# Where the products that gather the sample's attention outputs stand on TensorE

## The chip, the cores and the metric

The kernel runs on one core of one Trainium2 chip. The metric is the device time of one execution in microseconds (us); lower is better. Shares and rows come from one profiled execution, and the time to compare with is the median of the runs without a profile.

## What is computed

One inference step of a decoder layer for a prompt of 512 tokens and for 8 samples with one new token each, which share the parameters. What matters here is the attention: eight query heads in two groups, with three branches (compressed blocks, selected blocks, a sliding window) whose outputs are weighted by gates and added.

```python
z = rms_norm(x) @ w_in                      # projections of both groups of tokens
o = nsa_prompt(q, k_cmp, v_cmp, k_sel, v_sel, k_win, v_win, gates, cmp_k, cmp_v)
...
o, kw_buf, vw_buf = nsa_sample(q, pos_s, kc, vc, ks, vs, kw, vw, gt, ...)
...
mix = concat([conv_y, o], -1) @ w_out
h = x + rms_norm(mix)
y = h + rms_norm(square(relu(rms_norm(h) @ w_up)) @ w_down)
```

For the prompt each branch is a softmax over 512 keys at most, causal; for the samples the probabilities of all branches are already scaled by their gates and multiply the cached value rows.

## The kernel before, in words

Activations are feature-major: 128 features on the partitions, 520 token columns (512 of the prompt, 8 samples). Each engine has its own program, written out by hand in order; engines wait for each other by semaphores. So the order of TensorE's program is the order of its work.

**The sample's attention** ends ahead of the edit. For each of the 8 samples, the lines at 2044 multiply the transposed probabilities `PT` (32 columns per quarter of the array) by the rows of selected, window and compressed values, into both banks of the PSUM tile `PS`. The result holds, for each sample, products of all heads with partial sums in four quarters of the partitions. ScalarE copies `PS` into `od` (L888), and says so with `s_dA` at `DA_OD`. The **gather products** then make the outputs: two products of the new token's value with `PTn` (L2095), and one product per sample of `od` with the selector `osel` (L2098), which adds the four quarters and brings features back on the partitions. They write columns 0 to 63 of bank 1 of `PS` and signal `s_dP` (its sixth count, `DP_OT`). Two readers wait for it: ScalarE in its step 3, behind that step's exponentials, copies the high part into `oH` (L916 to L921), and VectorE in its step 4 subtracts for the low part (L1459 to L1464). TensorE's step 6 waits for VectorE before it starts the second row block in the same bank (L2084).

**The prompt's attention** is a loop over 22 steps (`STEPS`): four blocks of 128 query rows, two branches, and head pairs packed so that a step's scores fill two banks. The steps are pipelined by three (`LAG = 3`). In its iteration `s`, TensorE does, in this order:

- for step `s - 3`: transposes of the scaled probabilities (L2070) into `PR`, behind the scaling on VectorE (`s_pn`) and behind the copy of the transposes before (`s_ev`); in iteration 3 also behind the copy of `PcT` (`s_cE`, ScalarE's L885), which reads `PR`;
- if a row block begins with step `s - 4`: the products of the compressed branch (L2088);
- `scores(s)`: a mask by bf16 products (L2017), then queries by keys (L2022), behind the exponentials of step `s - 2` (`s_ex`), which read the same banks;
- the gather products, in one iteration;
- for step `s - 4`: probabilities by values (L2107), behind ScalarE's copy of the transposes.

VectorE's part of a step is a maximum (L1439) and, one step later, two small operations (L1447, L1449) and the scaling (L1455). ScalarE's order is: exponentials of step 0 (L880), the copy of `PcT`, the copy of `od`, exponentials of step 1, of step 2, then in its step 3 the copy of the first transposes (L912), exponentials of step 3, and the sample outputs (L919).

TensorE runs `scores(0)` and `scores(1)` among the sample's products, and the loop starts at 2. A matmul of fp32 operands stands as two records in the trace; a transpose and a bf16 product stand as one. Behind the loop come the projection by `w_out` and the MLP, in one TensorE program (L1633 and others).

Other queues near the edit: SP loads weight blocks 13, 14 and 18 and `x` again while the loop begins, by `s_dpv` and `s_split`; POOL waits for `s_cT`, `s_ta` and `s_pn`. Neither waits for `s_dP`.

Of the kernel before, what the change touches and what calls it, by code (L numbers as in the profile page):

```python
# [98 lines left out]
LAG = 3  # L99
# [3 lines left out]
def SPLITS(b):  # L103

    return b - 2
# [12 lines left out]
def hymba_step(nc, A):  # L118
    ctx = ExitStack()
    with ctx:  # L120
# [97 lines left out]
        for name, shape, dt in ffn:  # L218
            if name == "fs":
                with ExitStack() as scope:  # L220
                    scope.enter_context(nc.sbuf_tensor("fs_begin", [P, 2 * T], F32))
                    w19h_ = scope.enter_context(nc.sbuf_tensor("w19h", [P, BW], F32R))
            out[name] = sb(name, shape, dt)
        (cst, _, cosP, sinP, identb, maskb, uS, w2, biasc, kcBD, vcBD, kcS, vcS, pt_i, idx) = (out[n] for n, _, _ in base)
        (uP, yC, qT, kT, knew, vtok, gtok) = (out[n] for n, _, _ in mixer)
        (kf, zr0, sw1, XP, zr1, zr2, ktok, ropeX, ropeY, t1, t2, sg, gT, wg, wgs, gsel) = (out[n] for n, _, _ in inproj)
        zr = [zr0, zr1, zr2]
        first_w = yC[:, :, :].rearrange("p c t -> p (c t)")
# [1387 lines left out]
        def _(pe):  # L1616
# [21 lines left out]
            def half_group(s, c, pz, src_h, src_l, hf, done=None, k0=0, first=True):  # L1638

                cols = slice(hf * HT, (hf + 1) * HT)  # L1640
                for k in range(KT):
                    w = slice(k * 2 * P + c * P, k * 2 * P + (c + 1) * P)
                    for i, (W_, X_) in enumerate(((wH, src_h), (wH, src_l), (wL, src_h))):
                        mm = pe.matmul(pz[:, hf, 0:HT], W_[s][:, w], X_[k0 + k][:, cols],  # L1644
                                       start=(first and k == 0 and i == 0), stop=(k == KT - 1 and i == 2))
                if done is not None:
                    mm.then_inc(done, 1)
# [362 lines left out]
            def scores(s):  # L2010
                rs, br, i = STEPS[s]
                n = (i + 1) * P
                if s >= 2:
                    pe.wait_ge(s_ex, PROBS[s - 1])
                for g in range(G):
                    for x in range(len(rs)):
                        pe.matmul(PZ[s % 2][:, g, x * n + i * P:(x + 1) * n], identb[:, :], maskb[:, :],  # L2017
                                  start=(x == 0), stop=False, skip_group_check=True)
                for x, r in enumerate(rs):
                    for g in range(G):  # L2020
                        h = slice(g * HD, (g + 1) * HD)
                        mm = pe.matmul(PZ[s % 2][:, g, x * n:(x + 1) * n], qT[h, r, i * P:(i + 1) * P],  # L2022
                                       kT[h, br, 0:n], start=False, stop=True, skip_group_check=True)
                mm.then_inc(s_S, 1)
# [32 lines left out]
            for s in range(2, N_STEPS + LAG + 1):  # L2057
                u, w = s - LAG, s - LAG - 1
                if s == LAG:
                    pe.wait_ge(s_cE, 1)  # L2060
                if 0 <= u < N_STEPS:
                    rs, br, i = STEPS[u]
                    nr, n = len(rs), (i + 1) * P
                    pe.wait_ge(s_pn, PROBS[u + 1])
                    if u >= 1:
                        pe.wait_ge(s_ev, u)
                    for g in range(G):
                        for x in range(nr):
                            for j in range(i + 1):
                                mm = pe.transpose(PR[:, g, (j * nr + x) * P:(j * nr + x + 1) * P],  # L2070
                                                  Pb[u % 3][:, g, x * n + j * P:x * n + (j + 1) * P], ident[:, :])
                    mm.then_inc(s_T, 1)
                if s == N_STEPS + 1:
                    pe.wait_ge(s_cvl, CT)
                    pe.wait_ge(s_ol, QT - 1)
                    pe.wait_ge(s_split, SPLITS(B_OUT))
                    pe.wait_ge(s_ex, PROBS[N_STEPS - 1])
                    half_group(B_OUT % 2, 0, PA, actH, actL, 0)
                if w >= 0 and w in (0, *I_END):
                    i = STEPS[w][2]  # L2080
                    if i == 0:
                        pe.wait_ge(s_dA, DA_OD)
                    if i == 1:
                        pe.wait_ge(s_dV, DV_P + 4)  # L2084
                    if i >= 2:
                        pe.wait_ge(s_ol, i - 1)
                    for r in range(R):
                        pe.matmul(PS[:, i % 2, r * P:(r + 1) * P], vcBD[:, r % 2, :],  # L2088
                                  PcT[:, r // 2, i * P:(i + 1) * P], start=(r == 0), stop=False, skip_group_check=True)
                if s < N_STEPS:  # L2090
                    scores(s)
                if s == 2:
                    pe.wait_ge(s_dA, DA_OD)
                    for bi in range(2):
                        pe.matmul(PS[:, 1, 0:64], vtok[0:8, bi, QT, :], PTn[0:8, bi * 64:(bi + 1) * 64],  # L2095
                                  start=(bi == 0), stop=False, skip_group_check=True)
                    for b in range(NS):
                        mm = pe.matmul(PS[:, 1, b * 8:(b + 1) * 8], od[:, b * P:(b + 1) * P], osel[:, :],  # L2098
                                       start=False, stop=True, skip_group_check=True)
                    mm.then_inc(s_dP, 1)  # L2100
                if w >= 0:
                    rs, br, i = STEPS[w]
                    n = len(rs) * P
                    pe.wait_ge(s_ev, w + 1)
                    for j in range(i + 1):
                        for g in range(G):
                            mm = pe.matmul(PS[g * HD:(g + 1) * HD, i % 2, rs[0] * P:rs[0] * P + n],  # L2107
                                           vtok[:, br, j, g * HD:(g + 1) * HD], PTb[w % 2][:, g, j * n:(j + 1) * n],
                                           start=False, stop=(j == i), skip_group_check=True)
                    mm.then_inc(s_pv, 1)  # L2110
# [77 lines left out]
            s = (B_FFN + 1) % 2  # L2188
# [131 lines left out]
```

## Time and profile before

| | |
|---|---|
| median of 3 runs | 755.7 us (755.67, 755.7, 757.75) |
| profiled execution, its own time | 759.16 us |
| its span | 757.4 us |
| busy: TensorE matmul, weight load | 731.1 us (97%), 690.0 us (91%) |
| busy: VectorE, ScalarE, GpSimd | 458.1, 251.0, 319.7 us |
| chain that ended last, by engine | PE 74%, DVE 12%, issue 8%, ACT 3%, DMA 2% |
| mean granted TensorE clock | 0.99 |

The span is the time from the first to the last instruction of the program; the execution's own time has also what lies around it. Busy shares are means over stages: a TensorE that is busy for 97% of the span may still run slowly, when the clock granted to it is the lower of its two levels (1.2 instead of 2.4 GHz, shown as 0.50 and 1.00), since a slow matmul counts as busy for longer. So the order of reading is stage, chain of waits, the engine's own instructions, and the granted clock beside them.

### The profile page before, as it was taken

Reading aid. Unit: us, or ns where it says so; the run is one execution under the profiler, and the core shown is the slowest. Engines: PE = TensorE matmul, PEld = TensorE weight load, DVE = VectorE, ACT = ScalarE, POOL = GpSimd, SP = SyncE. Lnnn points to the kernel's source line nnn. Section 1 sums busy time; section 2 is a strip of 40 time slices with the busy share of each in tenths; the row PEclk is TensorE's granted clock in tenths of the full one; section 3 lists DMA queues with packets and bytes.
Section 4 is the critical chain, followed back from the end, with each engine's and each line's share of the span. In section 5 each row is a group of like instructions: output and inputs, shape, how many; then the busy total and the mean of one; then the engine's idle time right before and its main releaser. Section 6 shows DMA issues by size and latency. Waiting matters only on the chain.

```text
span 757.4 us, 14843 instructions
## 1 busy us (share of the span) xinstructions
PE 731.1 (97%) x6184; PEld 690.0 (91%) x6184; DVE 458.1 (60%) x673; ACT 251.0 (33%) x460; POOL 319.7 (42%) x131
## 2 busy tenths in 40 slices
PE   8999999899999998999999999999999999999993
PEld 6999999888898765799999999999999999999992
DVE  5999998687558788722685334700036777633136
ACT  6421335344656777642433222100002222210021
POOL 1200003022210022013444668668667786686674
PEclk9999999999999999999999999999999999999997
DMA  9543345467624921103323121442322313223103
GB/s 342 192 113 112 92 161 145 122 184 236 242 73 146 275 8 57 56 2 112 112 88 136 57 97 70 167 146 76 111 78 90 111 56 111 95 72 111 55 2 113
DMA packets 36036, 87.51 MB, mean 116 GB/s; under 512 B 7329, under 2 KB 23249, under 8 KB 29393
## 3 DMA queue, kind: packets, MB, share of 16 engines
q1 hardware_dynamic: 28752, 64.12, 27.0%
q0 software_dynamic: 3456, 16.78, 6.5%
q10 hardware_dynamic: 3776, 5.89, 2.1%
q8 instruction: 37, 0.61, 0.3%
q14 instruction: 15, 0.11, 0.1%
HBM read 80.38 MB, written 8.47 MB: 117 GB/s over the span
## 4 chain that ended last, share of the span: by engine, by line
PE 74%; DVE 12%; issue 8%; ACT 3%; DMA 2%; ACTq 1%; SPq 0%; DVEq 0%
PE PA L1633 23%; PE PB L1633 23%; PE PB L1985 6%; DVE yC L1099 3%; PE PB L1644 2%; PE PA L1644 2%; PE PR L1800 2%; PE PR L2070 2%; PE PS L1822 2%; DVE smx L1439 1%; DMA wraw<-wblk_dram 1%; DVE wL L1051 1%; PE PS L2044 1%; PE PS L2107 1%; PE PB L2022 1%
## 5 line engine op out<-in xcount | busy, mean ns | idle before, releaser
L503 POOL TENSOR_TENSOR wH<-wraw,zero 128x2048 fp32r<-128x2048 f32 x29 | 105.3, 3632 | 110.5 <-PE PB L1633 87.0
L506 POOL TENSOR_TENSOR wL<-wraw,wH 128x2048 fp32r<-128x2048 f32 x29 | 139.6, 4812 | 2.3
L1535 DVE TENSOR_TENSOR hL<-h,hH 128x520 f32 (+1 forms) x32 | 64.6, 2022 | 47.1 <-ACT hH L981 47.1
L979 ACT ACTIVATE h<-rl 128x520 f32<-128x520 f32 x32 | 20.4, 638 | 209.3 <-DVE rl L1530 208.6
L1099 DVE SCALAR_TENSOR_TENSOR yC<-uP,vec,yC 128x512 f32<-128x512 f32 (+1 forms) x135 | 83.7, 683 | 0.1
L1633 PE MATMUL PA<-hL,wH 128*128 128x260 f32 x240 | 67.7, 282 | 0.0
L1633 PE MATMUL PB<-hL,wH 128*128 128x260 f32 x240 | 67.7, 282 | 0.0
L1633 PE MATMUL PA<-hH,wL 128*128 128x260 f32 x240 | 67.7, 282 | 0.0
L1633 PE MATMUL PA<-hH,wH 128*128 128x260 f32 x240 | 67.7, 282 | 0.0
L1633 PE MATMUL PB<-hH,wL 128*128 128x260 f32 x240 | 67.7, 282 | 0.0
L1633 PE MATMUL PB<-hH,wH 128*128 128x260 f32 x240 | 67.7, 282 | 0.0
L548 POOL DMA_INDIRECT rks<-pool_ks_dram,idx x8 | 12.4, 1547 | 125.0 <-PE PB L1633 91.6
L1633 PE MATMUL PA<-cH,wH 128*128 128x260 f32 x176 | 50.0, 284 | 0.1
L1633 PE MATMUL PB<-cH,wL 128*128 128x260 f32 x176 | 49.8, 283 | 0.0
L1633 PE MATMUL PA<-cH,wL 128*128 128x260 f32 x176 | 49.8, 283 | 0.0
L1633 PE MATMUL PB<-oH,wL 128*128 128x260 f32 x176 | 49.8, 283 | 0.0
L1633 PE MATMUL PB<-oL,wH 128*128 128x260 f32 x176 | 49.8, 283 | 0.0
L1633 PE MATMUL PA<-oL,wH 128*128 128x260 f32 x176 | 49.8, 283 | 0.0
L1633 PE MATMUL PA<-oH,wL 128*128 128x260 f32 x176 | 49.7, 283 | 0.0
L1633 PE MATMUL PA<-cL,wH 128*128 128x260 f32 x176 | 49.7, 282 | 0.0
L1633 PE MATMUL PB<-cL,wH 128*128 128x260 f32 x176 | 49.7, 282 | 0.0
L1633 PE MATMUL PB<-cH,wH 128*128 128x260 f32 x176 | 49.6, 282 | 0.0
(514 smaller groups left out, 2247.7 us busy)
## 6 DMA issues: line engine op xcount, KB each, us to landing
wraw<-wblk_dram SPq DMA_DIRECT2D x41, 1024.0 KB, 4.8
wraw<-wblk_dram SPq DMA_DIRECT2D x10, 512.0 KB, 4.9
xT<-x_fm_dram SPq DMA_DIRECT2D x4, 520.0 KB, 5.3
xT<-x_fm_dram SPq DMA_DIRECT2D x1, 2080.0 KB, 12.7
y_fm_dram<-xT SPq DMA_DIRECT2D x8, 260.0 KB
rkw<-cwk_dram SPq DMA_DIRECT2D x8, 256.0 KB, 2.8
s_win_dram<-cwk_dram ACTq DMA_DIRECT2D x1, 2044.0 KB
s_win_dram<-cwv_dram ACTq DMA_DIRECT2D x1, 2044.0 KB
```

Of the source, the lines that this page charges most:

```text
L503: pool.tensor_tensor(wH[1 - s][:, :], wraw[s][:, :], zero[:, :].broadcast_to([P, BW]), ALU.add)\
L506: pool.tensor_tensor(wL[1 - s][:, :], wraw[s][:, :], wH[1 - s][:, :].bitcast(F32), ALU.subtract)\
L548: pool.indirect_dma_start(rks[b % 2][:, :], None, pools_s[0], bass.IndirectOffsetOnAxis(ap=idx[:, 4 + b:5 + b], axis=0))\
L979: act.activation(h2[c % 2][:, :], rl[c % 2][:, :], ACT.Square).then_inc(s_h2, 1)
L1099: dve.scalar_tensor_tensor(out=dst, in0=src, scalar=w, in1=first, op0=ALU.mult, op1=ALU.add)\
L1535: dve.tensor_tensor(lo, h2[c % 2][:, :], hi.bitcast(F32), ALU.subtract).then_inc(s_hl, 1)
L1633: mm = pe.matmul(pz[:, hf, 0:HT], W_[s][:, w], X_[k0 + k][:, cols], start=(first and k == 0 and i == 0), stop=(last and k == nk - 1 and i ...
L1644: mm = pe.matmul(pz[:, hf, 0:HT], W_[s][:, w], X_[k0 + k][:, cols], start=(first and k == 0 and i == 0), stop=(k == KT - 1 and i == 2))
L1800: mm = pe.transpose(PR[:, f % 2, (jj * 2 + g) * P:(jj * 2 + g + 1) * P], raw[:, g, jp * P:(jp + 1) * P], ident[:, :])
L1822: mm = pe.transpose(PS[:, q % 2, r * P:(r + 1) * P], src, ident[:, :])
L1985: mm = pe.matmul(acc, W_[s][:, w], X_[:, u % 2, x], start=(t == 0 and i == 0), stop=(t == 15 and i == 2), skip_group_check=True)
L2070: mm = pe.transpose(PR[:, g, (j * nr + x) * P:(j * nr + x + 1) * P], Pb[u % 3][:, g, x * n + j * P:x * n + (j + 1) * P], ident[:, :])
```

## The change

The ten gather products move from the loop's iteration 2 to its iteration 3 (`LAG` is 3). They keep their place within the iteration, behind `scores(s)`. In iteration 2 they came directly behind the third step's scores; in iteration 3 they come behind the first step's transposes and the fourth step's scores.

```diff
                 if s < N_STEPS:
                     scores(s)
-                if s == 2:
+                if s == LAG:
                     pe.wait_ge(s_dA, DA_OD)
                     for bi in range(2):
                         pe.matmul(PS[:, 1, 0:64], vtok[0:8, bi, QT, :], PTn[0:8, bi * 64:(bi + 1) * 64],
                                   start=(bi == 0), stop=False, skip_group_check=True)
                     for b in range(NS):
                         mm = pe.matmul(PS[:, 1, b * 8:(b + 1) * 8], od[:, b * P:(b + 1) * P], osel[:, :],
                                        start=False, stop=True, skip_group_check=True)
                     mm.then_inc(s_dP, 1)
```

## Rows read from the trace of the kernel before

PE is TensorE's matmul, PEld its weight load, DVE VectorE, ACT ScalarE, POOL GpSimd. In brackets at the end of an instruction's row: how long the engine was idle before it, and what ended the wait.

**Rows 1.** Windows: stretch, length, busy PE, PEld, DVE, ACT, POOL, granted clock, DMA share, GB/s

```profile
340.00:757.00 417.00, 404.78 (x3354) 402.79 (x3352) 190.78 (x192) 75.45 (x123) 276.58 (x80) 0.99 0.26 94
```

**Rows 2.** Chain of waits, start and length in us, from 245 to 268

```profile
255.29 1.24 DVE smx L1439
...
256.55 1.93 ACT KTb L880 x8
...
258.79 1.03 ACT PTb L912
```

**Rows 3.** TensorE's instructions in order of time, 245.5 to 266.5 (start us, length us)

```profile
247.00 1.13 PE L2022 MATMUL PA<-kT,qT 64*128 64x256 f32 x8
248.88 0.65 PE L2095 MATMUL PS<-PTn,vtok 8*128 8x64 f32 x4 [0.74 <-ACT od L888]
249.46 2.01 PE L2098 MATMUL PS<-osel,od 128*128 128x8 f32 x16
251.32 1.95 PE L2070 MATMUL PR<-ident,KTb 128*128 128x128 f32 x8
253.06 0.63 PE L2017 MATMUL PB<-maskb,identb 128*128 128x128 bf16 x4
...
255.17 1.09 PE L2070 MATMUL PR<-ident,Pb 128*128 128x128 f32 x8
256.10 1.06 PE L2088 MATMUL PS<-PcT,vcBD 128*128 128x128 f32 x8
256.99 0.39 PE L2017 MATMUL PA<-maskb,identb 128*128 128x128 bf16 x4
...
258.37 1.08 PE L2107 MATMUL PS<-KTb,vtok 128*64 128x512 f32 x4
259.96 1.06 PE L2070 MATMUL PR<-ident,Pb 128*128 128x128 f32 x8 [0.51 <-ACT PTb L912]
...
262.24 1.08 PE L2107 MATMUL PS<-PTb,vtok 128*64 128x512 f32 x4
263.25 1.09 PE L2070 MATMUL PR<-ident,KTb 128*128 128x128 f32 x8
```

**Rows 4.** Windows: the granted clock is the last number but two

```profile
139.00:141.50 2.50, 2.50 (x17) 2.25 (x17) 2.34 (x8) 0.44 (x1) 0.49 (x1) 0.50 0.81 159
228.00:231.00 3.00, 2.62 (x23) 2.48 (x23) 3.00 (x3) 1.21 (x2) 0.00 (x0) 1.00 0.46 162
248.00:251.00 3.00, 2.26 (x20) 2.06 (x18) 1.22 (x1) 3.00 (x14) 0.00 (x0) 1.00 1.05 431
251.50:254.50 3.00, 3.00 (x16) 2.65 (x17) 2.52 (x10) 2.85 (x11) 0.00 (x0) 0.50 1.01 433
255.00:260.00 5.00, 4.49 (x37) 2.99 (x34) 4.33 (x10) 3.40 (x12) 0.00 (x0) 1.00 1.23 251
```

**Rows 5.** VectorE's instructions in order of time, 244 to 268

```profile
245.54 2.14 DVE L1455 TENSOR_SCALAR KTb<-KTb,smr,gtok 128x128 f32<-128x128 f32 x8
...
252.10 2.14 DVE L1455 TENSOR_SCALAR Pb<-Pb,smr,gtok 128x128 f32<-128x128 f32 x8
...
266.24 0.96 DVE L1439 TENSOR_REDUCE smx<-PA 128x2 f32<-128x768 f32 x1 [0.76 <-PE PA L2022]
```

**Rows 6.** ScalarE's instructions in order of time, 244 to 262

```profile
246.88 1.02 ACT L885 ACTIVATE PcT<-PR 128x1024 f32<-128x1024 f32 x1 [1.82 <-PE PR L2053]
...
251.36 0.26 ACT L880 ACTIVATION_READ_ACCUMULATOR Pb<-PB,smx 128x1 f32 x1
...
253.31 1.05 ACT L912 ACTIVATE KTb<-PR 128x1024 f32<-128x1024 f32 x1
...
258.36 0.41 ACT L919 ACTIVATE oH<-PS 64x32 fp32r<-64x32 f32 x2
```

**Rows 7.** TensorE's instructions behind two earlier waits

```profile
137.02 1.25 PE L1800 MATMUL PR<-ident,rawc 128*128 128x128 f32 x8 [1.92 <-DVE XL L1203]
...
228.38 0.39 PE L1985 MATMUL PB<-XH,wH 128*128 128x256 f32 x1 [1.58 <-DVE XL L1203]
```

## The prediction

> **What bounds the kernel now.** I read the time by stages first. In the long stage behind the attention TensorE is busy for 404.78 of 417 us [rows 1], so whatever the attention loses reaches the end: nothing behind it has room to catch up. I then read the chain of waits and TensorE's instructions around the edit [rows 2, 3]. They show the end of the sample's attention at 248 us and the start of the prompt's attention loop. In the loop each step needs all three engines in turn: scores on TensorE (L2017, L2022), a maximum on VectorE (L1439), exponentials on ScalarE (L880), a scaling on VectorE (L1455), transposes on TensorE (L2070), a copy on ScalarE (L912), products on TensorE (L2107). The chain before the third group of transposes, at 259.96, goes: gather products, first transposes, fourth step's scores, maximum, exponentials, copy, transposes [rows 2, 3]. So the gather stands on the path, and TensorE waits 0.74 us for `od` in front of it.
>
> The second thing to see is the granted clock: 1.00 while the gather runs, 0.50 from 251.5 to 254.5, 1.00 again from 255 [rows 4]. The engine did little ahead of the fall: it waited, and then ran the gather, whose products stream only 8 or 64 columns each; the 16 of L2098 load a full 128x128 weight for 8 columns.
>
> **The change part by part.** The edit removes no instruction and adds none; it issues no DMA, and neither SP's nor POOL's queue waits for its semaphore. It moves ten matmuls, which stand as 20 records (4 of L2095, 16 of L2098), on TensorE behind two waits: for the first step's scaled probabilities (`s_pn`, with `s_cE`) and for the second step's exponentials (`s_ex`, in `scores(3)`).
>
> 1. The wait for `od` goes: 0.74 us [rows 3]. What is late next: the transposes could follow the third scores at 248.13 (247.00 + 1.13), because the scaling of the first step ended at 247.68 (245.54 + 2.14) [rows 5] and the copy of `PcT` at 247.90 [rows 6]. At full clock they take 0.93 us, the pitch from 255.17 to 256.10 [rows 3]: done at 249.06.
>
> 2. `scores(3)` needs the second step's eight exponentials. ScalarE ends them at 251.62 (251.36 + 0.26) [rows 6]; nothing in the edit makes that earlier, since `od` and `PcT` are copied ahead of them as before. TensorE therefore stands idle from 249.06 to about 251.65, some **2.6 us**, where before the gather filled 2.44 of them (248.88 to 251.32). That cover is gone; the gather is now paid behind the wait.
>
> 3. From 251.65 on TensorE is the late one. With prices as pitches at full clock [rows 3] (scores 1.38, from 256.99 to 258.37; gather 2.44; transposes 0.93; L2088 0.89, from 256.10 to 256.99; L2107 1.01, from 262.24 to 263.25): scores to 253.03, gather to 255.47, second transposes to 256.40, L2088 to 257.29, fifth scores to 258.67, products to 259.68. The third transposes start there, against 259.96: **0.28 us earlier**.
>
> 4. The others hide: the second transposes need L1455 done at 254.24 (252.10 + 2.14) [rows 5] and the copy done at 254.36 [rows 6], both before 255.47. VectorE's maximum could start at 254.27 rather than 255.29, so the exponentials would end about 257.5 (1.24 + 1.93 behind it [rows 2]), the copy of the sample outputs, L919, 0.4 later [rows 6], and the PTb copy at 259.0: before 259.68. L919 waits for the gather, with that copy and the later exponentials behind it on ScalarE; it gets the gather at 255.5, or at about 257 in the low clock, before its turn. VectorE's subtraction of the sample part follows L919 and is no later than before.
>
> 5. **The clock** decides the sign. First what a fall costs: at 0.50 the first transposes took 1.74 us (251.32 to 253.06) and the fourth scores 2.11 (253.06 to 255.17), against 0.93 and 1.38 at full clock [rows 3]: 3.85 - 2.31 = **1.54 us**. Lower end 0 (it falls into a wait); upper end 2.0, if the scores too had been slowed by 1.74/0.93 throughout. I take 1.54, since it is the same work. The gather has the weight shape of those transposes and the same pitch of 0.116 us at full clock, so I let the clock slow it alike.
>
> How many falls? Before: one, behind 0.74 us of idle and 2.44 us of gather. The trace has one other in mid-run, behind 1.92 us of idle and eight transposes [rows 7]: the clock stood at 0.50 from 139 to 141.5 [rows 4]. An idle stretch of 1.58 us at 226.8 brought none [rows 7]; the clock of 228 to 231 was 1.00 [rows 4]. After the edit there are two poor stretches where there was one: 2.6 us of idle, more than either, and then 2.44 us of gather, which lacks the 0.74 us of idle in front but would itself run partly slowed, and has transposes beside it as the idle stretch before 137 us had. Between them stand 1.4 us of scores, 2.6 when slowed. I take two falls: the first on the scores and the gather's start, the second on transposes, L2088 and the fifth scores. -0.28 + 2 x 1.54 = **+2.8 us** at the third transposes.
>
> Does it last? TensorE runs without a wait from there until VectorE, idle for 0.76 us, gets the seventh scores at 266.24 [rows 5]; so VectorE and ScalarE shift by the same amount, and later steps hang on these.
>
> The profiled execution had a span of 757.4 us and took 759.16 as a whole; with the sum that is 760.2 and 762.0. The median of the runs shown, 755.7, is 3.5 us below the profiled execution, so I add the sum to the median: **758.5 us**.
>
> One rule of the Trainium skill speaks otherwise. By "TensorE: Matmul & The Clock Gate", section "Why this matters for your kernels", it is idle gaps in mid-kernel that lower the clock; issued matmuls keep it up. By it the gather would bring no fall, which is the one-fall rival below. The trace leans against it: ahead of the fall at 251 us TensorE had been idle 0.74 us only, less than the 1.58 that brought none.
>
> **The rivals.**
> - *One fall.* The gather's stretch is broken up enough by slowed scores and L2088, and only the idle brings a fall: -0.28 + 1.54 = +1.26, 757.0 us. For it: the stretch is shorter than the one before. Against it: the gather ran directly before the fall seen.
> - *No fall, not slower.* Transposes directly behind the third scores and scores behind the wait keep the clock at 1.00 through both stretches. Place: TensorE from 251.65 to 259.7; price -0.28, 755.4 us. It decides if 2.6 us of idle behind 0.93 us of transposes is tolerated; 1.58 was, 1.92 was not.
> - *Three falls.* The slowed gather is so long that the clock falls again at once: -0.28 + 3 x 1.54 = +4.3, 760.0 us. Against it: the low stretch behind the gather was over by 255 [rows 4], with the engine at ordinary work.
> - *ScalarE in the gather's place.* If the gather ended after 258, L919 and the PTb copy behind it would wait; with two falls TensorE is later than that anyway, so it adds nothing.
>
> **How the numbers follow.** Two falls 0.54, one 0.23, none 0.12, three 0.08, and 0.03 for something that makes it faster and that I don't see. About 0.3% of this time (2.3 us) is what a measurement can tell from no change. The two-fall sum of 2.8 lies just 0.5 us beyond; a price of 1.3 per fall would already be inside it, and of the three runs before one stood 2.1 us above the others, so I count a quarter of that case (0.13) as no change. Slower: 0.41 + 0.08 = 0.49; the same: 0.13 + 0.23 + 0.12 = 0.48; faster: 0.03. The range runs from the no-fall case, 755.4, to the three-fall case, 760.0; both outer tails together hold under 0.2. With the case itself at prices from 1.3 to 2.0 the likeliest one alone spans 758.0 to 759.4.
>
> **What would show it.** Right: L2070 directly behind L2022 near 248.1; then an idle stretch of about 2.6 us, released by ScalarE's L880; L2098 between 253 and 257.5; two stretches at clock 0.50 between 251 and 262; the third transposes near 262.8; and the same distance from there to the end as before. Wrong: a clock of 1.00 through 255 to 262 (one fall or none), the wait in front of `scores(3)` under 2 us, or third transposes late by 2.8 us with the span not longer, which would mean that the loop takes the loss back.

## The result, and the profile after

The changed kernel takes 760.17 us (median of 4 runs, 759.84 to 761.81) against 755.75 us before on the same chip: ratio 1.0058 with a 95% interval of 1.0037 to 1.008. It is slower by 4.4 us, where 2.8 were forecast, and the median lies 0.17 us above the range given.

The two profiled executions can't be compared by their spans (757.4 us before, 758.6 after): ahead of the edit the first one lost 3.15 us that the second did not (its third scores start at 247.00 [rows 3], those of the changed kernel at 243.85), to longer waits around 126 and 137 us (1.20 and 1.92 us, where the changed kernel waited 0.66 and 0.79) and a low clock at 139 [rows 4]. So all distances below are counted from the start of the third scores, the first L2022 of the loop.

TensorE's instructions of the changed kernel around the edit, in order of time:

```profile
243.85 1.13 PE L2022 MATMUL PA<-kT,qT 64*128 64x256 f32 x8
244.92 1.09 PE L2070 MATMUL PR<-ident,KTb 128*128 128x128 f32 x8
248.53 0.40 PE L2017 MATMUL PB<-maskb,identb 128*128 128x128 bf16 x4 [2.51 <-ACT Pb L880]
248.85 1.21 PE L2022 MATMUL PB<-kT,qT 64*128 64x256 f32 x8
249.99 1.11 PE L2095 MATMUL PS<-PTn,vtok 8*128 8x64 f32 x4
251.03 3.58 PE L2098 MATMUL PS<-osel,od 128*128 128x8 f32 x16
254.47 1.95 PE L2070 MATMUL PR<-ident,Pb 128*128 128x128 f32 x8
256.21 1.91 PE L2088 MATMUL PS<-PcT,vcBD 128*128 128x128 f32 x8
257.91 0.63 PE L2017 MATMUL PA<-maskb,identb 128*128 128x128 bf16 x4
258.48 1.88 PE L2022 MATMUL PA<-kT,qT 64*128 64x256 f32 x8
260.28 1.08 PE L2107 MATMUL PS<-KTb,vtok 128*64 128x512 f32 x4
261.29 1.09 PE L2070 MATMUL PR<-ident,Pb 128*128 128x128 f32 x8
```

The wait for `od` is gone (L2095 has no bracket), and a wait of 2.51 us for ScalarE's exponentials stands in front of the fourth scores. The fourth scores take 1.46 us, 0.08 more than at full clock; from the gather to the fifth scores everything is slow: L2098 takes 3.44 us from its start to the next row, where it took 1.86 [rows 3]. The windows of the same kernel say why (the granted clock is the last number but two):

```profile
246.10:248.50 2.40, 0.00 (x0) 0.00 (x0) 0.16 (x1) 2.40 (x15) 0.00 (x0) 1.00 1.04 442
248.60:249.60 1.00, 1.00 (x10) 0.84 (x12) 0.93 (x5) 1.00 (x6) 0.00 (x0) 1.00 1.18 499
249.90:253.00 3.10, 3.10 (x16) 2.89 (x14) 3.03 (x10) 2.05 (x6) 0.00 (x0) 0.50 0.97 395
253.00:256.00 3.00, 3.00 (x16) 3.00 (x17) 0.92 (x3) 1.57 (x8) 0.00 (x0) 0.50 1.19 239
256.00:259.80 3.80, 3.80 (x20) 3.37 (x21) 0.00 (x0) 1.02 (x1) 0.00 (x0) 0.50 1.69 55
260.00:265.00 5.00, 5.00 (x35) 2.59 (x32) 4.36 (x10) 2.85 (x9) 0.00 (x0) 1.00 1.05 27
```

TensorE counts as fully busy from 248.6 to 265, and for some 10 us of that, from 249.9 to 259.8 at least, it runs at half its clock without a break. Before, the low stretch lay between 251 and 255 [rows 4]. The other engines wait for it; VectorE's maximum of the fifth scores, VectorE's instructions in order of time:

```profile
260.40 1.22 DVE L1439 TENSOR_REDUCE smx<-PA 128x4 f32<-128x1024 f32 x1 [6.48 <-PE PA L2022]
```

The third transposes come 261.29 - 243.85 = 17.44 us behind the third scores, against 259.96 - 247.00 = 12.96 before [rows 3]: 4.48 us later, which is the whole 4.4 us of the medians. From there to the end it is 497.3 us after (758.6 - 261.29) and 497.4 before (757.4 - 259.96), so nothing is won back and nothing more lost.

### The profile page after: what moved, and what is told of

Same layout as the page of the kernel before. It is cut to its first block, busy times and chain, and to the rows that moved or that the text cites. A ratio compares the mean times of both kernels' runs of the same rounds, so it can differ in the third digit from the quotient of the medians.

```text
span 758.6 us, 14843 instructions
## 1 busy us (share of the span) xinstructions
PE 732.2 (97%) x6184; PEld 690.8 (91%) x6184; DVE 458.0 (60%) x673; ACT 251.4 (33%) x460; POOL 320.4 (42%) x131
## 4 chain that ended last, share of the span: by engine, by line
PE 74%; DVE 12%; issue 9%; ACT 3%; DMA 1%; SPq 0%; DVEq 0%; ACTq 0%
PE PA L1633 23%; PE PB L1633 23%; PE PB L1985 6%; DVE yC L1099 4%; PE PB L1644 2%; PE PA L1644 2%; PE PR L1800 2%; PE PR L2070 2%; PE PS L1822 2%; DVE smx L1439 1%; DMA wraw<-wblk_dram 1%; PE PS L2107 1%; PE PA L2022 1%; DVE wL L1051 1%; PE PS L2044 1%
```

## The experiments

Single executions of one kernel differ by which low stretches they meet (the kernel before ran from 753.85 to 762.2 us over these series), so each kernel of the experiments was timed in eleven or twelve executions beside some 30 of the kernel before (the edit itself in four), and the profile of one is read for the mechanism. Of the others only the time and the mean clock are known. As a rough key, in the profiles a mean clock of 0.994 or 0.995 goes with no low stretch but the one at the kernel's very end, 0.993 with some 3.4 us more, 0.990 with 7, and 0.988 or 0.989 with 10. The distance is that from the third scores to the third transposes in the profiled execution.

| kernel | low stretch near 250 us, in the profile | distance, in the profile | median, us | ratio to before |
|---|---|---|---|---|
| before | about 3.4 us | 12.96 | 755.7 to 755.9 | |
| the edit | about 10 us | 17.44 | 760.17 | 1.0058 [1.0037, 1.008] |
| edit, wait filled (4 products) | about 3.4 us | 14.99 | 757.80 | 1.0023 [1.0002, 1.0044] |
| edit, wait filled (3 products) | none | 12.64 | 756.92 | 1.0008 [0.9986, 1.0029] |
| edit, gather's eight products left out | about 7 us | 13.75 | 756.69 | 1.0005 [0.999, 1.002] |
| edit, 64 columns | about 10 us | 17.34 | 759.88 | 1.0043 [1.0029, 1.0058] |
| edit, 128 columns | about 10 us | 17.16 | 758.79 | 1.0024 [1.0005, 1.0043] |
| edit, 3 products and 128 columns | none | 12.69 | 755.54 | 0.9996 [0.9978, 1.0014] |
| gather inside the wait | about 7 us | 14.37 | 756.90 | 1.001 [0.9987, 1.0033] |
| gather inside the wait, 128 columns | none | 11.80 | 754.83 | 0.998 [0.9963, 0.9997] |
| old place, 64 columns | about 3.4 us | 12.96 | 755.30 | 0.9991 [0.9974, 1.0008] |
| old place, 128 columns | none | 11.80 | 754.51 | 0.9982 [0.9964, 1.0001] |
| the same again | none | 11.81 | 754.28 | 0.9973 [0.9956, 0.999] |

**1. Fill the wait.** Plain products ahead of the fourth scores, into a bank of `PS` that L2088 overwrites:

```diff
+                if s == LAG:
+                    pe.wait_ge(s_dA, DA_OD)
+                    for _ in range(4):
+                        pe.matmul(PS[:, 0, :], ident[:, :], kT[:, 0, :], start=True, stop=True)
                 if s < N_STEPS:
                     scores(s)
```

> The edit, with four plain fp32 products of 512 columns (about 2.2 us) put into TensorE's wait ahead of scores(3); they write a bank that is overwritten later. Theory A (the loss is time at the low clock, and both the idle wait and the thin gather products are poor work that lowers it): the idle is gone, the gather remains poor, so one low stretch shorter than the 10.2 us of the edit, third transposes 13.9 to 15 us behind the start of the third scores (12.96 before the edit, 17.44 with it), 756.5 to 758 us. Theory B (only the idle wait lowers the clock): no low stretch there, third transposes 12.7 behind, 755 to 755.7 us. Theory C (the gather is paid behind the wait, the clock is a bystander): no gain, 760.2 us.

Measured: 757.80 us, and in the profile one low stretch in place of the long one. Windows of this kernel:

```profile
245.80:249.20 3.40, 3.40 (x10) 1.42 (x9) 1.08 (x5) 3.40 (x21) 0.00 (x0) 1.00 1.03 431
250.00:253.40 3.40, 3.40 (x32) 2.98 (x29) 3.33 (x11) 2.35 (x8) 0.00 (x0) 1.00 0.93 376
253.60:256.80 3.20, 3.20 (x19) 2.94 (x19) 0.27 (x1) 1.82 (x6) 0.00 (x0) 0.50 1.36 169
257.00:262.00 5.00, 5.00 (x36) 2.60 (x34) 3.87 (x10) 2.84 (x9) 0.00 (x0) 1.00 1.66 45
```

The scores and the gather (250 to 253.4) now run at full clock, and only what follows the gather is slow. So 3.4 us of added work made the way to the third transposes 2.45 us shorter (14.99 against 17.44), which theory C can't give. The median of 757.80 and the distance are A's; B expects no low stretch, and the profile has one. By time alone this run is weak: five of the twelve executions took 755.48 to 756.18 us at 0.994 or 0.995, so they met no low stretch there, and four took 759.85 to 761.38 at 0.990 to 0.993, for a reason that no trace shows. The four products overran: the fourth scores began 5.43 us behind the third (249.22 - 243.79) rather than 4.68.

**2. Leave out the eight products of `od`** (the samples' cached part is then not gathered; L2095 gives the signal):

```diff
-                    for b in range(NS):
-                        mm = pe.matmul(PS[:, 1, b * 8:(b + 1) * 8], od[:, b * P:(b + 1) * P], osel[:, :],
...
                     mm.then_inc(s_dP, 1)
```

> The edit with the eight products of od with the selector left out (the samples' part of the attention is then not gathered). Theory A: the idle wait alone is followed by one low stretch of three to four us at most; third transposes 12 to 13.7 us behind the start of the third scores, 755 to 756.5 us. Theory B: the low stretch stays about as long as with the edit, some 10 us, and only the products' own time, 1.9 us at full clock and 3.4 at the low one, is saved: 756.8 to 758.3 us. Theory C: 760.2 less 1.9, 758.3 us.

Measured: 756.69 us, distance 13.75. The wait in front of the fourth scores, and the windows:

```profile
248.33 0.61 PE L2017 MATMUL PB<-maskb,identb 128*128 128x128 bf16 x4 [2.51 <-ACT Pb L880]
```

```profile
245.00:247.70 2.70, 0.81 (x8) 0.58 (x6) 1.06 (x1) 2.70 (x15) 0.00 (x0) 1.00 1.04 434
247.90:254.50 6.60, 6.17 (x28) 5.04 (x29) 5.38 (x17) 5.31 (x23) 0.00 (x0) 0.50 0.98 381
255.00:260.00 5.00, 5.00 (x40) 3.12 (x40) 3.24 (x10) 2.74 (x10) 0.00 (x0) 1.00 1.71 70
```

Between the theories: the wait alone brings a stretch at 0.50 that lasts 6.6 us and more, through the fourth scores, L2095, the transposes and most of L2088. That is longer than A's four and shorter than B's ten. So the low stretch starts with the wait, ordinary work behind it does not end it at once, and with the gather's products in it, it is longer (10 us).

**3. Wider streams in the edit's place.** The selector stands in zeros, so that each product streams 64 columns and adds zeros in those of the other samples; weights and count stay:

```diff
-                        mm = pe.matmul(PS[:, 1, b * 8:(b + 1) * 8], od[:, b * P:(b + 1) * P], osel[:, :],
-                                       start=False, stop=True, skip_group_check=True)
+                        mm = pe.matmul(PS[:, 1, 0:64], od[:, b * P:(b + 1) * P], osel[:, 56 - 8 * b:120 - 8 * b],
+                                       start=False, stop=(b == NS - 1), skip_group_check=True)
```

> The edit with the same eight products of od, each now streaming 64 columns (the selector stands in zeros, and the products add up in the same 64 columns), same weights, same count. Theory A: the gather is no longer poor work; the idle wait alone is left, so the low stretch is 3 to 4 us rather than 10, 756.5 to 757.5 us. Theory B and theory C: no difference from the edit or a little slower for the wider stream, 760.2 to 760.8 us.

Measured: 759.88 us, and the profile is low for as long as with the edit. A's expectation failed here. Windows:

```profile
248.40:258.40 10.00, 9.92 (x46) 8.79 (x47) 5.37 (x17) 5.98 (x21) 0.00 (x0) 0.50 1.22 274
```

Five of the twelve executions had a mean clock of 0.990 and took 758.3 to 758.8 us, so theirs was probably shorter; none of them was traced.

**4. The same streams in the old place** (the kernel before with the edit of experiment 3):

> The kernel before, gather in its old place, its eight products of od streaming 64 columns. Theory A: the gather no longer lowers the clock, 0.74 us of idle alone doesn't either: no low stretch near 251 us, third transposes 12.0 to 12.4 us behind the start of the third scores rather than 12.96, 754.7 to 755.3 us. Theory B and C: as the kernel before, 755.8 us.

Measured: 755.30 us, on the edge of A's range, but the profile still has the low stretch and the distance of 12.96 that A excluded. Windows:

```profile
245.00:248.60 3.60, 2.86 (x25) 2.46 (x22) 1.22 (x1) 3.60 (x18) 0.00 (x0) 1.00 1.07 440
248.80:252.00 3.20, 3.20 (x17) 2.69 (x17) 2.51 (x10) 2.75 (x10) 0.00 (x0) 0.50 0.98 421
252.20:260.00 7.80, 7.29 (x60) 4.93 (x56) 6.37 (x17) 6.00 (x20) 0.00 (x0) 1.00 1.41 180
```

In the profile this width changes nothing in the old place either. Over the executions that is less sure: five of the twelve took 753.99 to 754.48 us at 0.994, as if without the low stretch, where 7 of the 35 of the kernel before had 0.994 or more, and the medians don't tell the two kernels apart (0.9991 [0.9974, 1.0008]). The next run asks whether a wider stream does more.

**5. 128 columns in the old place** (a selector of 184 columns; columns 64 to 127 of the bank are scratch):

```diff
+                        mm = pe.matmul(PS[:, 1, 0:P], od[:, b * P:(b + 1) * P], osel[:, 56 - 8 * b:184 - 8 * b],
```

> The kernel before, gather in its old place, its eight products of od streaming 128 columns (the selector in zeros; columns 64 to 127 are scratch). Theory A2 (the gather's short streams are what lowered the clock in its old place, and 64 columns with 0.74 us of idle were still too few): no low stretch near 250 us, third transposes 12.0 to 12.4 us behind the start of the third scores rather than 12.96, 754.5 to 755.2 us. Theory E (the stream's width doesn't matter, the wait for od or the change of work does it): one low stretch as before, 12.96 us, 755.7 us.

Measured: 754.51 us, distance 11.80, a little under A2's 12.0 to 12.4. One window over the whole stretch, then rows of TensorE's, from the third scores to the third transposes (its lines stand two further down than before):

```profile
240.00:270.00 30.00, 28.05 (x268) 20.30 (x259) 22.17 (x62) 24.79 (x81) 1.91 (x2) 1.00 0.93 195
```

```profile
243.61 1.14 PE L2024 MATMUL PA<-kT,qT 64*128 64x256 f32 x8
...
246.07 2.05 PE L2100 MATMUL PS<-osel,od 128*128 128x128 f32 x16
247.96 1.04 PE L2072 MATMUL PR<-ident,KTb 128*128 128x128 f32 x8
...
251.10 1.07 PE L2072 MATMUL PR<-ident,Pb 128*128 128x128 f32 x8 [0.82 <-ACT KTb L912]
...
255.41 1.06 PE L2072 MATMUL PR<-ident,Pb 128*128 128x128 f32 x8
```

The clock stays at 1.00 throughout. The sixteen times wider stream costs 1.89 us (246.07 to 247.96) where the thin one took 1.86 [rows 3] (1.81 in experiments 1 and 10). The weights are the same, and in both traces TensorE's weight load is busy without a gap through the block (1.70 of 1.70 us before, from 249.5; 1.80 of 1.80 here, from 246.1), so I read the pitch as that of the weight loads. What is late next is ScalarE's copy (0.82 us), so of the 1.54 us that a low stretch cost, 1.16 come out (12.96 - 11.80). Theory E falls. The time alone is on the edge of the noise here (0.9982 [0.9964, 1.0001]); experiment 11 repeats it.

**6. 128 columns in the edit's place.**

> The edit with the eight products streaming 128 columns. Theory A2: the idle wait of 2.5 us still lowers the clock, but the gather no longer holds it down, so the low stretch is 3.4 to 6.8 us rather than 10.2; third transposes 14.5 to 16 us behind the start of the third scores (17.44 with the edit), 757.3 to 758.8 us. Theory E: low stretch of 10 us, 17.3 us, 760 us, as with 64 columns.

Measured: 758.79 us. The median is within A2's range; the low stretch and the distance (17.16) of the profiled execution, which took 760.11 us, are not. Windows:

```profile
245.00:247.80 2.80, 1.05 (x10) 0.81 (x8) 1.22 (x1) 2.80 (x14) 0.00 (x0) 1.00 1.08 454
248.00:258.00 10.00, 9.44 (x43) 8.31 (x44) 5.37 (x17) 5.88 (x24) 0.00 (x0) 0.50 1.20 294
```

The clock falls towards the end of the idle wait, before the gather starts, and in this execution streams of 128 columns don't bring it back. Two of the twelve executions had a mean clock of 0.995 and took 755.6 us; nine had 0.988 to 0.990 (the edit's four: 0.988 and 0.989). Why these two escaped, and whether the wide streams shorten the low stretch in some of the others, isn't settled.

**7. Both: three plain products in the wait, 128 columns in the gather.**

> The edit with the idle wait filled by three plain products of 512 columns (2.6 us) and the gather's eight products streaming 128 columns. Theory A2: no low stretch near 250 us; third transposes 12.6 to 12.9 us behind the start of the third scores, 755.2 to 755.9 us: at full clock the new order costs nothing against the kernel before. Theory C (the order itself costs the 4.4 us, the clock is a bystander): 17 us and 760 us. Theory E: a low stretch behind the gather remains, 14.3 us.

Measured: 755.54 us, no low stretch, distance 12.69:

```profile
240.00:270.00 30.00, 29.68 (x266) 20.49 (x261) 21.34 (x59) 24.40 (x80) 1.91 (x2) 1.00 0.94 196
```

```profile
243.65 1.14 PE L2024 MATMUL PA<-kT,qT 64*128 64x256 f32 x8
...
245.64 2.74 PE L2095 MATMUL PS<-kT,ident 128*128 128x512 f32 x6
248.31 0.40 PE L2019 MATMUL PB<-maskb,identb 128*128 128x128 bf16 x4
...
256.33 1.09 PE L2072 MATMUL PR<-ident,Pb 128*128 128x128 f32 x8
```

This is the experiment that decides. The order is the edit's, the fourth scores start 4.66 us behind the third as they do with the edit (4.68), the gather stands behind them, and three products of no use are added; with the clock at 1.00 the 4.4 us are gone. Theory C falls.

The order isn't quite free, though. The kernel before lost time at the low clock too, and against the old order at full clock (experiment 5: 11.80, 754.51 us) this one is 0.89 us later and 1.0 us slower. So the edit's 4.48 us come apart like this: 4.75 at the low clock (17.44 - 12.69), 0.89 for the order (12.69 - 11.80), less the 1.16 that the old order had lost at the low clock.

**8. The gather inside the wait** (between the first transposes and the fourth scores, thin):

```diff
+                if s == LAG:
+                    pe.wait_ge(s_dA, DA_OD)
...
+                    mm.then_inc(s_dP, 1)
                 if s < N_STEPS:
                     scores(s)
-                if s == LAG:
...
```

> The gather, thin as before, in the edit's iteration but between the first step's transposes and scores(3), so in the wait that the edit leaves idle. Theory A: no idle of 2.5 us; the gather alone lowers the clock once, with the low stretch on the fourth scores and what follows; third transposes 13.5 to 14.5 us behind the start of the third scores, 756.3 to 757.3 us. Theory F (it is the distance of the gather from the wait for od that counts, not the idle left): as with the edit, 17 us and 760 us.

Measured: 756.90 us, distance 14.37; A's in size, with one long low stretch where I expected a short one. Windows:

```profile
247.40:252.60 5.20, 5.00 (x42) 4.13 (x40) 2.79 (x8) 5.20 (x26) 0.00 (x0) 1.00 1.05 438
252.80:259.40 6.60, 5.59 (x28) 4.96 (x28) 3.51 (x10) 4.08 (x12) 0.00 (x0) 0.50 1.19 285
```

Theory F falls, and the edit's iteration is not at fault: without the idle wait the median is 1.15 us above the kernel before (756.90 against 755.75) instead of 4.4. The profiled execution took 759.75 us, as it also met a low stretch at 137 us, ahead of the edit. Near 250 us the low stretch begins in TensorE's next wait, 1.36 us for ScalarE's first copy, which opens because the fourth scores are done earlier:

```profile
253.81 1.94 PE L2070 MATMUL PR<-ident,Pb 128*128 128x128 f32 x8 [1.36 <-ACT KTb L912]
```

**9. The gather inside the wait, 128 columns.**

> The gather between the first transposes and scores(3), its eight products streaming 128 columns: neither the idle wait nor the thin streams are left. If these two are all that lowers the clock there: no low stretch near 250 us, third transposes 11.7 to 12.3 us behind the start of the third scores, 754.3 to 755.2 us. If a third cause is left (the change of place itself): a low stretch of 3.4 us or more and over 13 us, 756 us or more.

Measured: 754.83 us, clock 1.00 throughout, distance 11.80:

```profile
240.00:270.00 30.00, 28.25 (x268) 20.29 (x258) 22.17 (x62) 24.79 (x81) 1.91 (x2) 1.00 0.92 196
```

```profile
251.07 1.06 PE L2072 MATMUL PR<-ident,Pb 128*128 128x128 f32 x8 [1.36 <-ACT KTb L912]
```

The same wait of 1.36 us as in experiment 8, and the clock stands it when the gather streams widely; in time, too, the two kernels differ (754.83 against 756.90). No third cause is needed for the old 11.80 us.

**10. Three plain products in the wait, gather thin.**

> The edit with the idle wait filled by three plain products, which end before the exponentials do (four overran by about 0.7 us), and the gather thin as before. Theory A (thin gather alone lowers the clock once here): one low stretch of 3.4 us behind the gather, third transposes 14.1 to 14.5 us behind the start of the third scores in the profile, 756.5 to 757.3 us. If only the idle wait matters: none, 12.7 us, 755.5 us, as with the wide streams.

Measured: 756.92 us, as A has it. The profiled execution was the fastest of its twelve (755.89 us) and shows no low stretch:

```profile
240.00:270.00 30.00, 30.00 (x284) 20.88 (x275) 21.37 (x58) 24.63 (x84) 1.90 (x2) 1.00 0.94 196
```

The other eleven had mean clocks of 0.990 to 0.993, this one 0.995, so what they met was not seen in a trace, and the forecast for the profile (14.1 to 14.5 us) failed: it has 12.64. What the times say: the same order with wide streams (experiment 7, another series on the same chip) is 1.4 us faster, about the price of one low stretch, and nine of its twelve executions lie under 756 us against one of twelve here. That the thin gather brought that low stretch is likely by this, not seen.

**11. Experiment 5 again.**

> The kernel of the fifth run once more (gather in its old place, 128 columns), for a narrower interval. If its gain is real: 754.4 to 755.0 us, 0.8 to 1.3 us below the kernel before on the same chip; if it was chance: within 0.3 us of it.

Measured: 754.28 us against 755.90, ratio 0.9973 [0.9956, 0.999]. The gain is real, and a little over the range forecast. The gather in its old place with wide streams beats the kernel before by 1.6 us here (1.2 us in the first series), and so the edit by more.

## Why the prediction was wrong, point by point

**The wait and what is late next (steps 1 and 2): right.** The transposes follow the third scores 1.07 us after these begin (1.13 forecast), and TensorE then idles 2.51 us (2.6 forecast), released by ScalarE's L880.

**The sum at full clock (step 3): right.** Experiment 7 has the edit's order at a clock of 1.00: 12.69 us against 12.96, 0.27 us earlier, where 0.28 was worked out. The sum compares with the old order as it ran, with its low stretch; at equal clock the new order is 0.89 us later (experiments 7 and 5).

**What hides (step 4): right that it hides, not in its details.** L919 was to find the gather done, and VectorE's subtraction (L1462) was to be no later. But the gather ran at the low clock throughout, so L919 waited 0.46 us for the gather and the copy behind it 1.39 us for the second transposes, and neither decided, as TensorE was later still. L1462 came 19.40 us behind the third scores instead of 14.34, behind VectorE's 6.48 us of waiting for the fifth scores, and it held up nobody either. ScalarE's rows:

```profile
254.65 0.41 ACT L919 ACTIVATE oH<-PS 64x32 fp32r<-64x32 f32 x2 [0.46 <-PE PS L2098]
256.45 1.02 ACT L912 ACTIVATE PTb<-PR 128x1024 f32<-128x1024 f32 x1 [1.39 <-PE PR L2070]
```

**The clock (step 5): right that it decides, wrong in how much of it.** The step that failed is "I take two falls: the first on the scores and the gather's start, the second on transposes, L2088 and the fifth scores", each at 1.54 us (3.08 together), with the clock back up between them. There was one unbroken stretch of 10 us, which cost 4.73. By the rows it cost, against the pitches at full clock: scores 0.08 (248.53 to 249.99 for 1.38), gather 2.04 (249.99 to 254.47 for 2.44), transposes 0.81, L2088 0.81, fifth scores 0.99 (257.91 to 260.28 for 1.38); together 4.73, less 0.28 is 4.45. The largest term, the gather itself at half the clock, I had put half in and half out of the low stretch.

I had set the case with this size, three falls, aside at 0.08, because the low stretch seen before "was over by 255 [rows 4], with the engine at ordinary work". The order was another there: the gather had run at full clock ahead of the fall, and the low stretch held transposes and scores alone. After the edit the fall comes with the wait, so the gather falls inside. Experiments 2, 3 and 6 show what that does: with the eight products gone the low stretch still lasts 6.6 us, so ordinary work behind the wait did not end it quickly; with them it lasts 10 in the profiles, whether they stream 8, 64 or 128 columns. What keeps the clock down that long stays open. So does one part of what starts it: the first transposes stand directly in front of the wait in every kernel here that has it, and no run parts the two.

**That it lasts (right).** 497.3 and 497.4 us from the third transposes to the end.

**The rivals.** ScalarE in the gather's place: no. One fall (757.0 us forecast): it is the kernel with the wait filled and the gather thin, 757.80 and 756.92 us (experiments 1 and 10). No fall (755.4): experiment 7, 755.54 us. Three falls gave 760.0 us, and 760.17 was measured; its mechanism, a slowed gather behind which the clock does not come back, is also the nearest to what the trace shows. The range ended exactly on that sum and left nothing for the spread of the runs, which I had named (2.1 us).

**The rule of the Trainium skill**, "TensorE: Matmul & The Clock Gate", "Why this matters for your kernels", that idle gaps in mid-kernel lower the clock: experiment 6 against experiment 7 agrees, since filling the gap alone is worth 3.25 us (758.79 to 755.54). The page speaks of longer gaps than the 2.51 us here, though, so the measurement goes beyond it. That issued matmuls are enough to keep the clock up is not borne out: with the gap filled, thin products cost 1.4 us more than wide ones (experiments 10 and 7), and in the old place the low stretch of the profile goes when the streams are widened (experiments 5 and 11).

## What to carry to other kernels

A short block of thin products that fills a wait is not free to move: when it leaves, the wait becomes idle time, and the block is paid behind it, possibly at half the clock. Before moving work on TensorE, mark in the trace every idle stretch and every block that streams few columns, and ask which of them will stand next to each other; then price a low stretch with all that lies in it, the moved block first. Compare orders at the same clock, too: the one you start from may hold a low stretch of its own. Where a thin block takes as long with wider streams, widening them with zeros costs next to nothing (0.03 to 0.08 us here), and in place it gained 1.2 to 1.6 us (the second series is clear of noise, the first just not).

## What the runs showed of the hardware

- A low clock that began in an idle stretch or just behind it went on under full work: for 6.6 us at least through scores, L2095, transposes and most of L2088 (experiment 2), for 10 us with the gather in it (the edit, experiments 3 and 6).
- In the profiles a wait of 1.36 us was passed at full clock behind wide streams and became the start of a low stretch behind thin ones (experiments 9 and 8).
- Fp32 products with a 128x128 weight took almost the same time at 8 and at 128 streamed columns at full clock: 1.81 to 1.86 and 1.89 us for sixteen records (experiment 1 and the kernel before, experiment 5). At half the clock they took 3.44 and 3.57 us (the edit, experiment 6).
- Useless work made the kernel faster: three products in the idle wait and wide streams, 755.54 us against 760.17 (0.9996 and 1.0058 of the kernel before).
